# Attention heads of a two-block network: bias and row maximum one query block ahead instead of two, with the conditioning products between bias and weighting

**Profile.** One profiled execution on the slowest core, in us unless ns is written; L12 is line 12 of the kernel. 1 busy time (PEld: TensorE's weight loads), 2 busy tenths in 40 slices (PEclk: granted clock), 3 DMA queues, 4 the chain that ended last, 5 costly groups with the idle time before them and its releaser, 6 DMA issues.

```text
span 2646.1 us, 32721 instructions
## 1 busy us (share of the span) xinstructions
PE 2532.6 (96%) x12324; PEld 2087.7 (79%) x12324; DVE 1395.9 (53%) x1780; ACT 702.4 (27%) x993; POOL 676.0 (26%) x368
## 2 busy tenths in 40 slices
PE   7999999999999999999999989999999989899997
PEld 5777777777787888888888868888888878688875
DVE  7856664734644552355135673277777764534344
ACT  4232222222211110011001232065666651222121
POOL 3232322322333333333333422200000003222221
PEclk9999999999999999999999989999999999899998
DMA  4133333422321111111121111100000002111011
GB/s 169 47 115 132 104 128 112 136 80 81 127 87 48 48 48 48 49 53 49 48 64 48 56 45 37 48 17 9 16 8 8 9 9 66 32 32 40 32 40 71
DMA packets 44681, 158.17 MB, mean 60 GB/s; under 512 B 5396, under 2 KB 6676, under 8 KB 44474
## 3 DMA queue, kind: packets, MB, share of 16 engines
q1 hardware_dynamic: 38596, 135.15, 15.5%
q10 hardware_dynamic: 6006, 21.93, 2.3%
HBM read 146.03 MB, written 13.39 MB: 60 GB/s over the span
## 4 chain that ended last, share of the span: by engine, by line
PE 84%; DVE 11%; issue 3%; ACT 1%; DVEq 0%; DMA 0%; ACTq 0%; SPq 0%
PE PS L556 65%; PE PS L1019 4%; PE PS L952 3%; PE PS L958 2%; PE PS L991 2%; DVE SC L1891 1%; PE PS L597 1%; DVE cols L2221 1%; PE PS L589 1%; PE PS L942 1%; PE PS L744 1%; DVE H L1708 1%; PE PS L709 1%; DVE SC L1848 1%; PE PS L1108 1%
## 5 line engine op out<-in xcount | busy, mean ns | idle before, releaser
L556 PE MATMUL PS<-H,w_hl 128*128 128x512 f32 x6624 | 1552.6, 394 | 52.2 <-DVE H L1708 18.4
L556 PEld LDWEIGHTS PS<-H,w_hl 128*128 128x128 f32 x6624 | 1246.5, 189 | 338.5 <-issue 45.3
L531 POOL CAST w_hl<-w_raw 128x1024 fp32r<-128x1024 f32 x180 | 200.4, 1113 | 1906.7 <-PE PS L556 1490.6
L533 POOL TENSOR_TENSOR w_hl<-w_raw,w_hl 128x1024 fp32r<-128x1024 f32 x180 | 466.0, 2589 | 14.4
L556 PE MATMUL PS<-FF,w_hl 128*128 128x512 f32 x1056 | 239.8, 389 | 0.0
L556 PEld LDWEIGHTS PS<-FF,w_hl 128*128 128x128 f32 x1056 | 198.3, 188 | 41.1
L952 PE MATMUL PS<-CKV,QN 128*128 128x512 f32 (+1 forms) x576 | 141.9, 364 | 0.0
L1435 ACT ACTIVATE SC<-SC,vec 128x1024 f32<-128x1024 f32 x22 | 25.4, 1152 | 392.5 <-DVE SC L2087 392.4
L1019 PE MATMUL PS<-PT,CKT 128*128 128x256 f32 x960 | 123.3, 287 | 1.5 <-DVE PT L2237 1.5
L1019 PEld LDWEIGHTS PS<-PT,CKT 128*128 128x128 f32 x960 | 120.3, 195 | 2.4 <-DVE PT L2237 1.7
L2237 DVE TENSOR_TENSOR PT<-PS,PT 128x512 fp32r<-128x512 f32 (+1 forms) x192 | 103.6, 596 | 22.9 <-ACT PT L1531 22.4
(11 more groups left out here) (298 smaller groups left out, 2407.5 us busy)
## 6 DMA issues: line engine op xcount, KB each, us to landing
w_raw<-in_units SPq DMA_DIRECT2D x182, 512.0 KB, 3.5
AW<-in_ada SPq DMA_DIRECT2D x48, 512.0 KB, 4.1
X<-in_x SPq DMA_DIRECT2D x8, 512.0 KB, 9.7
SC<-in_x ACTq DMA_DIRECT2D x8, 512.0 KB, 3.5
out<-X ACTq DMA_DIRECT2D x8, 512.0 KB, 3.1
m_part<-GTA ACTq DMA_DIRECT2D x7, 512.0 KB, 4.0
M<-m_part SPq DMA_DIRECT2D x7, 512.0 KB, 7.3
g_part<-GTB ACTq DMA_DIRECT2D x6, 512.0 KB, 2.8
```

Of the source, the lines that this page charges most:

```text
L531: pool.tensor_copy(hi_part, raw).then_inc(w_hi, 1)
L533: pool.tensor_tensor(lo_part, raw, hi_part.bitcast(F32), ALU.subtract).then_inc(w_split, 1)
L556: mm = pe.matmul(PS[:, out_at + a:out_at + a + m], w(s, wp, w0 + k), src[:, o:o + m], start=(k == 0 and wp == 0 and xp == 0), stop=(k == k ...
```

**Timings so far.**

| quantity | value |
| --- | --- |
| time, median of 3 runs | 2648.13 us (2645.7 to 2648.32) |
| time of the profiled execution | 2648.13 us |
| span of the profile | 2646.1 us |
| TensorE matmuls busy | 2532.6 us (96%) |
| VectorE busy | 1395.9 us (53%) |
| ScalarE busy | 702.4 us (27%) |
| GpSimd busy | 676.0 us (26%) |
| granted TensorE clock, mean | 0.982 of full speed |
| the four heads in the trace | about 147 to 665 us |

**Task.**

```python
def block(args):                                   # one block of 128 queries
    qi, i = args
    s = jnp.einsum('bqhcd,bkhcd->bhcqk', qi, k).astype(jnp.float32) * scale
    s = s + bias.transpose(2, 0, 1)[None, :, None]
    s = jnp.where((rel >= 0)[None, None, None], s, -1e30)
    p = jax.nn.softmax(s, axis=-1)
    a = p[:, :, 0] - lam * p[:, :, 1]
    return jnp.einsum('bhqk,bkhd->bqhd', a.astype(v.dtype), v)

def ada_params(cond_act, w, b):                    # conditioning of the second block
    mod = cond_act @ w + b
    return jnp.split(mod, 3, axis=-1)
```

**Modification.**

- One buffer holds the first score map instead of two; SQ is not used for scores any more.
- VectorE's order in a query block t was: read-outs of slot (t,0), copy of the block's output, `combine` of t+1, `biased` of t+2, read-outs of slot (t,1), conditioning products. It becomes: wait for the transposes of t, `biased` of t+1, read-outs of slot (t,0), a conditioning product ("bias" place), `combine` of t+1, copy of the block's output, a conditioning product ("out" place), read-outs of slot (t,1).
- The conditioning products are spread over the new places, at most one per place, in blocks with "pa" and "pb" too; before, a block with a "pb" projection had one and the others had two. They write their unused full-width result to SQ instead of TMP0, except in the "norm" places.
- The head's start no longer does `biased` of block 1. The queue that loads the AW tiles follows the new places.

```diff
--- before.py
+++ after.py
@@ -145,16 +145,13 @@
 
 def ada_places():
 
-
     places = {}
     n = 0
     for h in range(HEADS_C - 1):
-        weighed = [t for t in range(QT_N) for s in range(2) for kind, _, half in SLOTS[h].get((t, s), [])
-                   if kind == "pb" and half == 0]
-        here = sorted([("out", t) for t in range(QT_N)] + [("out", t) for t in range(QT_N) if t not in weighed],
-                      key=lambda at: at[1])
-        for place, t in here + [("norm", QT_N)] * 2 + [("start", QT_N)]:
-            if h == 0 and t < 1 or h == HEADS_C - 2 and place == "start" or n == ADA_TILES:
+        here = [("bias", t) for t in range(QT_N - 1)] + [("out", t) for t in range(QT_N)]
+        here = sorted((t, place) for place, t in here) + [(QT_N, "norm")] * 2 + [(QT_N, "start")]
+        for t, place in here:
+            if h == 0 and t < 2 or h == HEADS_C - 2 and place == "start" or n == ADA_TILES:
                 continue
             places.setdefault((h, t, place), []).append(n)
             n += 1
@@ -278,7 +275,7 @@
     TRI = at("TRI", P, F_AT + 61728)
     PA = SC[:, 0:2 * PADX]
     PB = at("PB", 2 * PADX, X_AT)
-    SA = [at("SA", T, X_AT), SQ]
+    SA = at("SA", T, X_AT)
     SB = ACC
     GTA = at("GTA", T, X_AT + 4096)
     GTB = at("GTB", T, X_AT + 8192)
@@ -484,8 +481,9 @@
                         load_until(dn_unit[kind, i] + 2)
                 if (h, t) == (0, 1):
                     sp.wait_ge(lo, before("diff", "split"))
-                for k in ADA_AT.get((h, t, "out"), []):
-                    load_ada(k)
+                for place in ("bias", "out"):
+                    for k in ADA_AT.get((h, t, place), []):
+                        load_ada(k)
             if h + 1 < HEADS_C:
                 load_until(dn_unit["v", h + 1] + 1)
                 for place in ("norm", "start"):
@@ -732,7 +730,7 @@
             pe.wait_ge(aa_ready, h * 8 + (t + 1))
             take(1, b("diff", 1) + 17 * h + 1 + 2 * t)
             for kb in range(t + 1):
-                mm = pe.transpose(PS[:, 1024 + kb * P:1024 + (kb + 1) * P], SA[t % 2][:, kb * P:(kb + 1) * P], ident[:, :])
+                mm = pe.transpose(PS[:, 1024 + kb * P:1024 + (kb + 1) * P], SA[:, kb * P:(kb + 1) * P], ident[:, :])
             mm.then_inc(done[1], 1)
 
         def weigh_values(h, t):
@@ -1292,7 +1290,7 @@
         def exps(h, t):
             n = (t + 1) * P
             act.wait_ge(neg_ready, h * 8 + (t + 1))
-            for c, S in enumerate((SA[t % 2], SB)):
+            for c, S in enumerate((SA, SB)):
                 o = 2 * (t % 2) + c
                 act.activation(S[:, 0:n], S[:, 0:n], ACT.Exp, bias=cols[:, 8 + o:9 + o],
                                accum_out=cols[:, 50 + o:51 + o]).then_inc(exp_ready, 1)
@@ -1856,7 +1854,7 @@
 
             n = (t + 1) * P
             o = 2 * (t % 2)
-            S0, S1 = SA[t % 2], SB
+            S0, S1 = SA, SB
             v.wait_ge(exp_ready, h * 16 + (2 * t + 2))
             chain(v.reciprocal(cols[:, 14:16], cols[:, 50 + o:52 + o]))
             chain(v.tensor_tensor(cols[:, 20:21], cols[:, 15:16], cols[:, 5:6], ALU.mult))
@@ -1902,21 +1900,24 @@
             for k in ADA_AT.get((h, t, place), []):
                 if k == 0:
                     v.wait_ge(c_silu, 2)
-                ada(k, ACC if place == "norm" else SQ if place == "start" else TMP0)
+                ada(k, ACC if place == "norm" else SQ)
 
         def diff_head(h):
             for t in range(QT_N):
-                slot(h, t, 0)
+                if t + 1 < QT_N:
+                    v.wait_ge(done[1], before("diff", 1) + 17 * h + 2 + 2 * t)
+                    biased(h, t + 1)
+                    slot(h, t, 0)
+                    ada_at(h, t, "bias")
+                    combine(h, t + 1)
                 v.wait_ge(done[1], before("diff", 1) + 17 * h + 3 + 2 * t)
                 chain(v.tensor_copy(OC[:, t * P:(t + 1) * P], PS[:, 1024:1024 + P]))
                 v.sem_inc(free[1], 1)
                 v.sem_inc(oc_ready, 1)
-                if t + 1 < QT_N:
-                    combine(h, t + 1)
-                if t + 2 < QT_N:
-                    biased(h, t + 2)
+                ada_at(h, t, "out")
+                if t + 1 == QT_N:
+                    slot(h, t, 0)
                 slot(h, t, 1)
-                ada_at(h, t, "out")
             norm_scale(h + before("diff", "norm"), h * 9 + (before("diff", 2) + 8), None, T, P, 1e-5)
             ada_at(h, QT_N, "norm")
             v.wait_ge(done[3], h * 9 + (before("diff", 3) + 9))
@@ -1936,7 +1937,6 @@
             biased(h, 0)
             combine(h, 0)
             ada_at(h - 1, QT_N, "start")
-            biased(h, 1)
 
         v.sem_inc(ada_used, 2)
         head_start(0)
```

**Predicted.** The prediction took TensorE to bound the heads, with 22.7 us of waits to recover; 12 to 15 us would remain, a gain of about 8 us: 2648.1 - 8 = 2640 us, between 2630 and 2654 us.

**After the run.** The kernel now needs 0.6% more time.

The changed kernel takes 2660.38 us (median of 5 runs, 2659.18 to 2665.52) against 2645.70 us of the kernel before in the same comparison. The ratio is 1.006, with a 95% interval of 1.0047 to 1.0074: slower by about 15 us, where 2640 us was forecast. The two profiled executions lie a little further apart, with spans of 2646.1 and 2663.1 us.

The account below looks back on a forecast made before the run.

Parts of the forecast that it names:

- TensorE bounds the heads: In the heads, TensorE was taken as the limit, with 22.7 us of idle time in waits.
- this idle time is all that VectorE can move: In the heads, VectorE can give back only TensorE's waits: 11.3 us for combined weights, 8.3 + 3.1 us for read-outs.
- the new order shortens the last head: Last head, without products: the chain of bias passes and exponentials fits under a slot of 5.7 us.
- its waits would go: Last head: since the chain fits under a slot of 5.7 us, TensorE's waits there should go.
- no wait behind blocks with two full gate slots: Blocks with two full gate slots: two TensorE stretches of about 5.7 us beside the attention; neither order makes it wait.
- the size of the products' effect: Ahead of `combine`: two bias passes, two exponentials of about 0.8 us each, up to one 1.5 us product, sometimes two passes.
- 1 to 4 us in each middle head: Middle heads: products ahead of `combine` and the "pb" read-out leave or cause 1 to 4 us of waits per head.
- the two long waits of the first head: First head: waits of 2.89 and 1.47 us should shrink to about 1 us together.
- 12 to 15 us in all: All heads: 12 to 15 us of TensorE waits left out of 22.7 us, a gain of about 8 us.
- The rival of the prediction: Six or so projection blocks: products delay `combine` and "pb" read-out, 3 to 4 us each, about 2657 us; slower: chance 0.24.

**Why the prediction was wrong.**

The main cause: the change puts two conditioning products of VectorE into most of the blocks that hold the short "pa" and "pb" projections, in an order that leaves VectorE no reserve there. With the changed order and no product in those blocks the kernel took 2633.8 us, against 2644.2 us of the kernel before beside it; the changed kernel took 2660.4 us, against 2645.7 us. Taking those products out gives back more than the whole loss.

- That TensorE bounds the heads was right: its idle time there, 22.7 us before and 29.0 us after, equals its listed waits. That this idle time is all that VectorE can move was not: the larger part of the loss is longer matmul time, of which more below.
- That the new order shortens the last head, which has no products, was right; that its waits would go was half right. TensorE's waits there went from 6.1 to 2.9 us, and the way from the head's first transposes to its last normalization matmuls from 101.4 to 98.4 us. The prediction saw no wait behind blocks with two full gate slots. Before the change there were four, of 1.18 us each, at the transposes of block 1 of every head, and with the new order all four are gone.
- The step that failed is the size of the products' effect. The prediction put `combine` behind two bias passes and two exponentials of 0.8 us each and a product of 1.5 us, 4.7 us together, "or two passes for some". In block 2 of the third head TensorE's own work between two sets of transposes is 8.3 us, and VectorE's row from the bias pass to the end of the weighting took 9.4 us (469.16 to 478.54 us). The negation (1.99 us), the "pa" read-out (1.3 us) and the weighting itself (1.7 us) were not in the 4.7 us, and the product had two passes (2.5 us). TensorE waited 2.35 us. A second product of two passes stood ahead of the next read-out: 2.93 us. In the kernel without products in such blocks the same row, in block 2 of the second head, took 7.0 us (313.69 to 320.71 us); with the 0.7 us ahead of it and the output copy behind it, it filled 8.1 of the 8.3 us, so there was no room for a product.
- So the forecast waits came out too small. The prediction left 1 to 4 us in each middle head, about 1 us at the two long waits of the first head (2.89 and 1.47 us), and 12 to 15 us in all. With the change the middle heads had 8.4 and 8.9 us of waits. In the first head the wait of 2.89 us went, but the transposes of blocks 6 and 7 waited 4.78 and 3.10 us (1.22 and 1.47 us before). Where the products were kept out, the waits were 12.9 us: the forecast sum fits that kernel, not the changed one.
- The term that was missing is TensorE's clock. The waits grew by 6.3 us in the heads, but matmul busy time for the same work by 11.7 us. In 20 us around the two waits of 2.35 and 2.93 us the granted clock was 0.83, a mixture of the levels 2.4 and 1.2 GHz, and the 24 matmuls behind them took 7.65 us instead of 5.7. In the kernel without products in those blocks the clock in the heads is 1.00. The Trainium skill ("TensorE: Matmul & The Clock Gate", section "What's actually happening") has the half clock as the default, which activity releases; the trace agrees in direction, since the clock falls behind stretches with waits (0.83 here, 1.00 without these waits).
- The rival of the prediction, that products delay both the weighting and the "pb" read-out by 3 to 4 us in each of six blocks, to about 2657 us, was the better story. In the four such blocks of the middle heads the waits rose from 5.9 to 17.3 us, 2.8 us each on average. That its number came so near the result is in part luck: six times 3 to 4 us are 18 to 24 us, the waits of all heads grew by 6.3 us, and the clock, which it did not have, made up the rest.

Neither half of the change is harmless. The new order with the products where they were before (one in a "pb" block) took 2655.6 us; the old order with the new spread took 2653.8 us. In both VectorE has a product to do in blocks where TensorE has least to do meanwhile. Moving the products within the block did not help much: with both behind the read-outs the kernel took 2657.7 us, because the next block's bias pass was then late and the next scores waited about 4.5 us, twice. With only the second one behind the "pb" read-out it took 2653.7 us.

The strongest other explanation was the negation of two columns between the bias pass and the exponentials. With the change it starts while GpSimd splits a weight unit, and it took 1054 ns on average instead of 271. Without it the changed kernel took 2656.3 us, 4.1 us less; measured each against the kernel before beside it, the loss only fell from 14.7 to 13.9 us. So it accounts for some 1 to 4 us. In the fast variant, the one without products in the projection blocks, it was still held up for 1.92 us in a block with "pa" and "pb", and TensorE did not wait for it.

What stays open: the old order with no product in the projection blocks was not tried, so the 10 us that the fast variant gains over the kernel before are not divided between order and spread, but for the 3 us of the last head and the waits of 1.18 us in the three others. The output copy was not moved either: with the change it stands between the weighting and the transposes, which began 0.64 us behind the weighting in block 2 of the third head, against 0.11 us in block 6 of the first head before. And not every wait lowered the clock: before the change one of 2.89 us had 24 matmuls at full speed behind it (5.68 us). What decides it no run shows.

**What to carry to other kernels.**

Filler work for an engine with idle time is placed by the slack of each block, not by the mean: 53% busy said nothing of blocks in which VectorE's fixed row, with what stands right ahead of it and behind it, took 8.1 of 8.3 us. When a chain is shortened from two blocks ahead to one, list for the shortest block what stands between its start and the next, in order, held-up instructions included, before anything is added. When TensorE nearly fills its time, a new wait can have a second price in half-clock matmuls behind it, and here that was the larger one (11.7 us beside 6.3 us).

**What the runs showed of the hardware.**

- A VectorE operation on 128x2 elements took 169 ns at the least and up to 2.23 us. With the change it began at 471.01 us in block 2 of the third head and ended at 473.00 us; GpSimd's subtraction of two SBUF tensors ran from 470.60 to 472.97 us. So the small operation ended only with the other one. In that kernel 22 of the 32 such operations took over 0.3 us, and each ended 0.02 to 0.03 us behind a subtraction of GpSimd. The Trainium skill ("SBUF — State Buffer", section "SBUF: two separate sides") states an exclusive lock on the port pair that GpSimd shares with a VectorE operation in a two-port mode or with two SBUF inputs: whichever starts first holds it for its whole instruction. The trace agrees for this operation: in that block 0.03 us lie between the two ends.
- Less waiting was not less time: the new order with the old spread had 19.3 us of waits in the heads, against 22.7 us before, and was 1.0037 as long. Behind a wait of only 1.80 us, eight score matmuls took 4.05 us and the next 24 matmuls 7.54 us, at a granted clock of 0.80 in that stretch.
